# Expert weights as one 96 KB row per partition, loaded mostly two chunks at a time, with a tenth place used once

**Profile.** How to read it: one execution, slowest core, us unless ns; L and a number is a source line. 1 busy time by engine, 2 the same in 40 slices (tenths; PEclk the granted TensorE clock), 3 DMA queues, 4 the chain that set the end, 5 groups by cost and what they waited for, 6 DMA issues and landing times.

```text
span 1297.6 us, 25611 instructions
## 1 busy us (share of the span) xinstructions
PE 1109.6 (86%) x10254; PEld 569.1 (44%) x10255; DVE 357.5 (28%) x1024; ACT 234.7 (18%) x500; POOL 6.3 (0%) x24
## 2 busy tenths in 40 slices
PE   6999999999999979967996888867796688869795
PEld 4777887888863423322332323322231233323231
DVE  2189324422332222211221221211121122212122
ACT  2131235211141111110110111100010011111012
POOL 1000000000000000000000000000000000000000
PEclk9999999999999989998998988988798899999798
DMA  9989431333769999999999999999999999999996
GB/s 393 424 372 376 159 130 65 146 134 130 302 253 395 428 427 427 428 428 428 429 428 428 428 428 429 429 429 428 429 428 429 428 429 428 428 428 428 429 427 266
DMA packets 35491, 476.30 MB, mean 367 GB/s; under 512 B 3900, under 2 KB 5308, under 8 KB 6622
## 3 DMA queue, kind: packets, MB, share of 16 engines
q1 hardware_dynamic: 34048, 474.45, 87.2%
q10 hardware_dynamic: 1406, 1.32, 0.4%
HBM read 473.65 MB, written 2.10 MB: 367 GB/s over the span
## 4 chain that ended last, share of the span: by engine, by line
PE 56%; DMA 39%; DVE 2%; ACT 1%; issue 1%; SPq 0%; ACTq 0%; DVEq 0%
DMA big<-in_w_down 31%; PE bank L1722 15%; PE low L1197 14%; DMA big<-in_w_gu 8%; PE bank L1756 7%; PE low L1426 3%; PE low L1212 2%; PE bank L1684 2%; PE bank L1197 2%; PE bank L1648 1%; ACT h L452 1%; PE bank L1729 1%; PE bank L1229 1%; DMA big<-in_trunk_w 1%; PE bank L1257 1%
## 5 line engine op out<-in xcount | busy, mean ns | idle before, releaser
L1722 PE MATMUL bank<-big,h 128*32 128x512 f32 x2816 | 370.6, 655 | 90.3 <-DMA big<-in_w_gu 87.7
L1722 PEld LDWEIGHTS bank<-big,h 128*32 128x32 f32 x2816 | 83.1, 114 | 317.9 <-issue 179.6
L1756 PE MATMUL bank<-big,h 128*32 128x256 f32 x2816 | 171.3, 392 | 56.2 <-DMA big<-in_w_down 47.3
L1197 PE MATMUL low<-h,big 128*128 128x256 f32 x832 | 184.6, 381 | 0.0
L1197 PEld LDWEIGHTS low<-h,big 128*128 128x128 f32 x832 | 156.5, 190 | 24.7 <-issue 3.2
L452 ACT ACTIVATE h<-h 128x256 f32<-128x256 f32 x44 | 18.3, 416 | 720.1 <-DVE h L1143 720.1
L1756 PEld LDWEIGHTS bank<-big,h 128*32 128x32 f32 x2816 | 88.5, 112 | 126.1 <-DMA big<-in_w_down 51.6
L452 ACT ACT_TABLE_LOAD x68 | 87.2, 1283 | 5.0 <-PE bank L1462 1.7
L1154 DVE TENSOR_TENSOR side<-bank,side 128x512 f32<-128x512 f32 x44 | 30.4, 692 | 202.0 <-PE bank L1756 202.0
L1061 DVE TENSOR_SCALAR side<-iota,work 128x32 f32 (+1 forms) x90 | 17.4, 238 | 225.2 <-issue 225.2
L1082 DVE TENSOR_TENSOR h<-bank,h 128x256 f32<-128x256 f32 x45 | 19.1, 425 | 145.8 <-PE bank L1648 145.8
(11 more groups left out here) (273 smaller groups left out, 728.6 us busy)
## 6 DMA issues: line engine op xcount, KB each, us to landing
big<-in_w_gu SPq DMA_DIRECT2D x128, 2048.0 KB, 25.8
big<-in_w_down SPq DMA_DIRECT2D x64, 2048.0 KB, 27.1
big<-in_trunk_w SPq DMA_DIRECT2D x32, 2048.0 KB, 12.2
x<-in_x_t SPq DMA_DIRECT2D x1, 1024.0 KB, 5.1
out_y_tok<-x SPq DMA_DIRECT2D x4, 256.0 KB, 2.5
big<-in_c_init_t SPq DMA_DIRECT2D x1, 516.0 KB, 29.0
big<-in_rpb SPq DMA_DIRECT2D x1, 512.0 KB, 31.7
out_c_new<-big ACTq DMA_DIRECT2D x1, 512.0 KB
```

Of the source, the lines that this page charges most:

```text
L1197: ins = pe.matmul(to, w[:, k, b * P:(b + 1) * P], src[:, k, :], start=k == 0, stop=k == KD - 1, skip_group_check=half is not None)
L1722: ins = pe.matmul(up_sum(q), mo["xg"][:, k % 2, k // 2, :], up_weights(expert_slot(e, j), i, q), start=False, stop=k == KD - 1, skip_group ...
L1756: ins = pe.matmul(bank[7][q * SLOTS:(q + 1) * SLOTS, 0:QW], mo["actt"][:, k % 2, k // 2, :], down_weights(expert_slot(e, GU_CHUNKS + j), i ...
```

**Starting point.**

| | before |
|---|---|
| time, median of 3 | 1300.0 us (1299.3 to 1302.85) |
| profiled execution: time, span | 1299.38 us, 1297.6 us |
| PE busy | 1109.6 us (86%) |
| DMA queue q1 | 34048 packets, 474.45 MB |
| share of the chain that ended last | PE 56%, DMA 39% |
| loads of w_gu | 128 issues of 2048 KB |
| loads of w_down | 64 issues of 2048 KB |

**Task.**

```python
def _moe(x, lp):
    t = x.reshape(B * L, D)
    logits = (t @ lp['w_router'] + lp['b_router']).astype(jnp.float32)
    top_val, top_idx = lax.top_k(logits, TOP_K)
    gate = jax.nn.softmax(top_val, axis=-1).astype(x.dtype)
...
    def expert_block(args):
        xb, e = args
        hgu = xb @ w_gu[e] + b_gu[e]
        h_glu, h_lin = jnp.split(hgu, 2, axis=-1)
        h_glu = jnp.minimum(h_glu, SWIGLU_LIMIT)
        h_lin = jnp.clip(h_lin, -SWIGLU_LIMIT, SWIGLU_LIMIT)
        act = (h_lin + 1) * (h_glu * jax.nn.sigmoid(SWIGLU_ALPHA * h_glu))
        return act @ w_down[e] + b_down[e]
...
    out = jnp.zeros((T + 1, D), x.dtype).at[slot_tok].add(ys)[:T]
```

**Change tried.** A host-side layout and the load schedule change, with some tiles of the mixer moved to other places so that the space for ten chunks (160 KB per partition) can be had. The two tensors w_gu and w_down become one, in which each partition of an expert has one contiguous row of 96 KB. Most loads cover two neighbouring chunks (32 KB per partition). A tenth place outside the ring of nine takes chunk 0 of expert 0 only, so every other chunk's place shifts by one. A load of two waits until both places are free.

```diff
-EXPERT_RING = 9
+PLACES = 10
+EXPERT_RING = PLACES - 1
+ONCE = PLACES - 1
 PER_EXPERT = 6
 AHEAD = EXPERT_RING - PER_EXPERT
 TURN = 3
+LOADS = [[(0, 1), (1, 2), (3, 2), (5, 1)], [(0, 2), (2, 2), (4, 2)], [(0, 2), (2, 2), (4, 2)]]
+FIRST_LOADS = [[(0, 1), (1, 2), (3, 2), (5, 1)], [(0, 1), (1, 2), (3, 1), (4, 1), (5, 1)]]
+LAST_LOADS = [(0, 2), (2, 2), (4, 1), (5, 1)]
...
         def expert_slot(e, j):
 
-            return (e * PER_EXPERT + j) % EXPERT_RING
+            return (e * PER_EXPERT + j - 1) % EXPERT_RING if e + j else ONCE
+
+        def loads(e):
+
+            return FIRST_LOADS[e] if e < 2 else LAST_LOADS if e == NE - 1 else LOADS[e % TURN]
...
-            def load_expert(e, i, j):
-
-
+            def load(e, i, j, n):
                 slot = expert_slot(i, j)
-                w, at = (w_gu, j) if j < GU_CHUNKS else (w_down, j - GU_CHUNKS)
-                sp.dma_start(expert_ring[:, slot * CHUNK:(slot + 1) * CHUNK],
-                             w[bass.ds(e, 1), at, :, :].rearrange("o p n -> (o p) n")
+                sp.dma_start(expert_ring[:, slot * CHUNK:(slot + n) * CHUNK],
+                             w_expert[bass.ds(e, 1), :, j * CHUNK:(j + n) * CHUNK].rearrange("o p n -> (o p) n")
                              ).then_inc(expert_in[slot], 16)
 
-
-
-            for j in range(PER_EXPERT):
-                if j == PER_EXPERT - 2:
-                    sp.wait_ge(S["merge_read"], 3 * KD)
-                    for ahead in range(AHEAD):
-                        if ahead == AHEAD - 1:
-                            sp.wait_ge(S["state_stored"], 48)
-                        load_expert(1, 1, ahead)
+            sp.wait_ge(S["state_stored"], 48)
+            load(1, 1, 1, 2)
+            for j in (1, 3):
                 sp.wait_ge(S["chunk_used"], N_TRUNK - RING + j + 1)
-                if j == PER_EXPERT - 1:
-                    sp.dma_start(bgu, b_gu).then_inc(S["bgu_in"], 16)
-                load_expert(0, 0, j)
+                load(0, 0, j, 2)
+            sp.wait_ge(S["merge_read"], 3 * KD)
+            load(0, 0, 0, 1)
+            load(1, 1, 3, 1)
+            sp.wait_ge(S["chunk_used"], N_TRUNK - 1)
+            load(0, 0, 5, 1)
+            sp.wait_ge(S["chunk_used"], N_TRUNK)
+            sp.dma_start(bgu, b_gu).then_inc(S["bgu_in"], 16)
+            load(1, 1, 0, 1)
...
-            for j in range(AHEAD, PER_EXPERT):
+            for j in (4, 5):
                 sp.wait_ge(S["chunk_used"], first_passes * PER_EXPERT + (N_TRUNK + j - AHEAD + 1 - PER_EXPERT))
-                load_expert(1, 1, j)
+                load(1, 1, j, 1)
...
-                for j in range(PER_EXPERT):
-
-                    used = j - AHEAD + 1 - PER_EXPERT * (j >= AHEAD)
-                    sp.wait_ge(S["chunk_used"], passes[j < AHEAD] * PER_EXPERT + (N_TRUNK + used))
-                    load_expert(e, i, j)
+                for j, n in loads(i):
+                    last = j + n - 1
+                    used = last - AHEAD + 1 - PER_EXPERT * (last >= AHEAD)
+                    sp.wait_ge(S["chunk_used"], passes[last < AHEAD] * PER_EXPERT + (N_TRUNK + used))
+                    load(e, i, j, n)
...
 def _experts(w, chunks):
 
     e, k, n = w.shape
-    w = w.reshape(e, chunks, k // (chunks * P), P, n).transpose(0, 1, 3, 2, 4)
-    return w.reshape(e, chunks, P, k * n // (chunks * P))
+    w = w.reshape(e, chunks, k // (chunks * P), P, n).transpose(0, 3, 1, 2, 4)
+    return w.reshape(e, P, k * n // P)
...
-        "w_gu": _experts(a["w_gu"][0], GU_CHUNKS),
-        "w_down": _experts(a["w_down"][0], DN_CHUNKS),
+        "w_expert": np.concatenate([_experts(a["w_gu"][0], GU_CHUNKS), _experts(a["w_down"][0], DN_CHUNKS)], axis=2),
```

More of the change, by code:

```diff
@@ L44 @@
 TURN = 3
+LOADS = [[(0, 1), (1, 2), (3, 2), (5, 1)], [(0, 2), (2, 2), (4, 2)], [(0, 2), (2, 2), (4, 2)]]
+FIRST_LOADS = [[(0, 1), (1, 2), (3, 2), (5, 1)], [(0, 1), (1, 2), (3, 1), (4, 1), (5, 1)]]
+LAST_LOADS = [(0, 2), (2, 2), (4, 1), (5, 1)]
 GU_CHUNKS, DN_CHUNKS = 4, 2
-FINAL_SLOT = ((NE - 2) * PER_EXPERT + 3) % EXPERT_RING
+FINAL_SLOT = ((NE - 2) * PER_EXPERT + 3 - 1) % EXPERT_RING
 MOD_GROUPS, MOD_CHUNKS = 3, 4
@@ L69 @@
 MERGES_AHEAD, MERGES_AFTER = [[], [], [], [2, 3]], [[], [], [0, 1], [4, 5, 6, 7]]
-Z = {name: 4 * i for i, name in enumerate(PROJ)}
+Z = {"va": 0, "qm": 4, "km": 8, "vm": 12, "om": 32, "cg": 36, "ka": 40, "qa": 44, "cu": 48}
+Z_BLOCKS = 52
+Z_TAIL = 16
 PAR_WIDTHS = [("norm1", KD), ("norm2", KD), ("b_mod", 48), ("b_in", 60),
@@ L83, with hybrid_layer @@
 N_TAB = T_ALL + 1
-def hybrid_layer(nc, trunk_w, w_gu, w_down, x_t, params, w_gate, b_gate, m_init, k_ctx_t, v_ctx,
+def hybrid_layer(nc, trunk_w, w_expert, x_t, params, w_gate, b_gate, m_init, k_ctx_t, v_ctx,
                  c_init_t, rpb, w_router, b_router, b_gu, b_down, final_g,
@@ L95, in sem @@
             return ctx.enter_context(nc.semaphore(name))
-        big = sb("big", [P, EXPERT_RING * CHUNK])
+        big = sb("big", [P, PLACES * CHUNK])
         ring = big[:, 0:RING * CHUNK].rearrange("p (r c) -> p r c", r=RING)
-        expert_ring = big[:, 0:EXPERT_RING * CHUNK]
+        expert_ring = big[:, 0:PLACES * CHUNK]
         x = sb("x", [P, KD, TOK])
@@ L106, in hybrid_layer @@
         gain = sb("gain", [P, 2, KD, 2])
-        rstd = sb("rstd", [P, TOK])
         ident = sb("ident", [P, P])
@@ L114, in hybrid_layer @@
         first_tab = sb("first_tab", [1, 1], I32)
-        zf = big[:, RING * CHUNK:RING * CHUNK + 4 * len(PROJ) * TOK]
+        zf = big[:, RING * CHUNK:RING * CHUNK + Z_BLOCKS * TOK]
         z = zf.rearrange("p (a b) -> p a b", b=TOK)
         merged = sb("merged", [P, KD, TOK])
-        wgate = sb("wgate", [P, KD, 16])
         bgate = sb("bgate", [MH, 4])
@@ L146, in carve_all @@
             return out
-        tail = carve_all(big[:, RING * CHUNK + 4 * len(PROJ) * TOK:EXPERT_RING * CHUNK],
+        tail = carve_all(big[:, RING * CHUNK + Z_TAIL * TOK:(RING + 2) * CHUNK],
                          [("cinit", [2, MH, P + 1]), ("abias", [NH, L]), ("selrow", [MH, P], MH)])
@@ L174, in hybrid_layer @@
         cond = mf[:, 6 * TOK:7 * TOK].rearrange("p (k c) -> p k c", k=KD)
+        wgate = mf[:, 7 * TOK:7 * TOK + KD * 16].rearrange("p (k c) -> p k c", k=KD)
+        rstd = work[:, 2824 - TOK:2824]
         conv_sq = af[:, 0:4 * TOK].rearrange("p (a b) -> p a b", a=4)
@@ L228, in hybrid_layer @@
         chunk_in = [sem(f"chunk_in{i}") for i in range(RING)]
-        expert_in = [sem(f"expert_in{i}") for i in range(EXPERT_RING)]
+        expert_in = {i: sem(f"expert_in{i}") for i in (0, 1, 2, 4, 5, 6, 7, 8, ONCE)}
         S = {}
@@ L271, in expert_slot @@
         def expert_slot(e, j):
-            return (e * PER_EXPERT + j) % EXPERT_RING
+            return (e * PER_EXPERT + j - 1) % EXPERT_RING if e + j else ONCE
+        def loads(e):
+            return FIRST_LOADS[e] if e < 2 else LAST_LOADS if e == NE - 1 else LOADS[e % TURN]
+        loaded, arrivals = {i: 0 for i in expert_in}, {}
+        for e in range(NE):
+            for j, _ in loads(e):
+                loaded[expert_slot(e, j)] += 16
+                arrivals[e, j] = loaded[expert_slot(e, j)]
         def expert_arrived(eng, turn, e, j):
-            uses = TURN * PER_EXPERT // EXPERT_RING
-            eng.wait_ge(expert_in[expert_slot(e, j)],
-                        turn * (16 * uses) + 16 * ((e * PER_EXPERT + j) // EXPERT_RING + 1))
+            if (e, j) in arrivals:
+                a_turn = arrivals[e + TURN, j] - arrivals[e, j] if e >= TURN and e + TURN < NE - 1 else 0
+                eng.wait_ge(expert_in[expert_slot(e, j)], turn * a_turn + arrivals[e, j])
         def late_bank(t):
@@ L392, in _ @@
                 for i in range(TURN):
-                    later_expert(turn * TURN + i, i)
+                    later_expert(turn * TURN + i, TURN + i)
             for e in range(NE // TURN * TURN, NE):
-                later_expert(e, e % TURN)
+                later_expert(e, e)
             before_last = table(sp, NE - 1 + T_BEFORE, 1, MAX_PASS)
@@ L485, in keep_proj @@
                 for b in range(4):
-                    func(z[:, 4 * i + b, :], bank[2 * (i % 2) + b // 2][:, (b % 2) * TOK:(b % 2 + 1) * TOK],
+                    func(z[:, Z[PROJ[i]] + b, :], bank[2 * (i % 2) + b // 2][:, (b % 2) * TOK:(b % 2 + 1) * TOK],
                          ACT.Identity, bias=pcol("b_in", 4 * i + b)).then_inc(S["proj_kept"], 1)
@@ L523, in late_block @@
                     act.wait_ge(S["block_made"], 3 * (t // 4) + t % 4 + 1)
-                func(z[:, 4 * EARLY + t, :], late_bank(t), ACT.Identity, bias=pcol("b_in", 4 * EARLY + t)
+                func(z[:, Z[PROJ[EARLY + t // 4]] + t % 4, :], late_bank(t), ACT.Identity, bias=pcol("b_in", 4 * EARLY + t)
                      ).then_inc(S["proj_kept"], 1)
@@ L1775, in _ @@
             keep_residual()
-            with pe.Fori(1, NE // TURN) as turn:
-                for e in range(TURN):
+            with pe.Fori(0, NE // TURN - 1) as turn:
```

(5 more changed lines are left out.)

**Predicted.** The prediction took the weight stream to set the end: 1300 + 4.9 (one chunk less queued) + 3 (later gaps) - 6 (larger rows) = 1302 us, range 1293 to 1310 us.

**After the run.** Change in run time: +0.42%.

The changed kernel takes 1304.67 us (1303.17 to 1306.52, 5 runs) against 1299.3 us of the kernel before (1298.15 to 1302.85, 5 runs). The ratio is 1.0042, with a 95% interval of 1.0024 to 1.0060. In a later set of runs on one chip the same kernel took 1306.88 us against 1298.31 us, ratio 1.0066 (1.0047 to 1.0086). It is slower, by 5.4 to 8.6 us.

A forecast was written before the change was run, and what follows sets the result against it.

The forecast's parts named there:

- What bounds the kernel: Where the change acts, the stream of weights sets the end: 428 GB/s at full DMA share, 4.90 us per 2 MB chunk.
- One chunk less ahead of that moment: Before 413 us, expert 2's chunk 3 pairs with chunk 2: fourteen chunks issued, not fifteen; some 10 us dry, +4.9 us.
- The tenth place brings nothing: At the stream's start, the tenth place fills earlier, up to 380.83 us, but that lead is lost in the 413.3 us wait.
- Later gaps: In later experts, two two-pass experts in a row leave short gaps, with two chunks queued instead of three: +3 us.
- Rows of 32 KB: In the weight stream, rows of 32 KB halve some 10 ns fixed cost per 612 ns packet: 0.8% of 870 us, -6 us.
- The way to the other side: Weight stream: fixed packet cost twice as large and no gaps, giving 1292 us; faster by over 0.3% had chance 0.28.

**Why the prediction was right, and which terms were off.**

The main cause, outright: with chunks 2 and 3 of an expert in one load, that load waits for the place of chunk 3, and so for the expert before to use chunk 0 in its last pass; meanwhile the stream of weights, which sets the end, has one chunk less queued and runs dry. With these pairs split and all else as changed, the kernel took 1299.33 us where the changed one took 1306.88 us and the one before 1298.31 us on the same chip.

- **What bounds the kernel.** The forecast was that the weight stream sets the end. Right: behind its last byte the span was 13.7 us before and 14.1 us after. From the moment near 411 us at which the stream starts for good, when the pass that it waits for has used chunk 0 of expert 1, it took 869.9 us before and 877.6 us after.
- **One chunk less ahead of that moment, +4.9 us, after a dry stretch of some 10 us.** Right in mechanism and size: 14 expert chunks were issued ahead of it where there had been 15, the gap was 9.3 us, and no transfer started from 405 to 410 us. Splitting that one pair took the gap to 4.6 us and the stream down by 4.1 us. The time fell by 2.0 us, within an uncertainty as large.
- **The tenth place brings nothing.** Right: with the place and all loads single the time was 1298.56 us against 1298.45 us before. One chunk is loaded sooner, and the stream then waits sooner for the same event.
- **Later gaps, +3 us.** Right in kind and mis-sized: this is the term that was off. With rows of 16 KB in both, pairs made the stream 13.2 us longer than single loads (883.1 against 869.9 us); without the one chunk that is 8.3 us, of which 6.1 us are idle time (the mean share of the 16 DMA engines without a packet, summed over time). The forecast took the queue of two chunks (9.8 us) to be just enough behind a lone expert of two passes and counted gaps only for two such experts in a row. Of the 7.1 us that the stream of the changed kernel stood idle after 425 us, 3.5 us are at 647 us, behind two such experts in a row, close to the forecast; but there were gaps at 499, 943 and 1120 us too, each behind an expert of two passes with one of a single pass ahead of it. The other 2.2 us go with longer packets beside the gaps; why they were longer is open.
- **Rows of 32 KB, -6 us.** Right, and near in size: with the same pairs but rows of 16 KB the stream was 5.5 us longer. The guess of some 10 ns of fixed cost per packet was near: 2 x 613 - 1213 = 13 ns saved for each pair of rows. In a stretch without gaps (960 to 1100 us) the rate rose from 428.5 to 431.6 GB/s, 0.7%, and the forecast's 0.8% for doubled rows gives the same 0.7% with 164 of the 192 chunks in such rows. The Trainium skill, "DMA: Bandwidth & Descriptors", section "Where 436 GB/s comes from", puts the ceiling of the 16 ports into SBUF at 435.2 GB/s; the trace agrees in that no long stretch went above it, and an estimate by that figure is that at most 1.6% was to be had from 428.3 GB/s. The same section says that for transfers from HBM a limit near 358 GB/s binds; this trace does not bear that out: its stream from HBM, with one core at work, ran at 428 GB/s.
- **The sum.** Forecast was +4.9 + 3 - 6 = +2 us. By the profiles it is +4.9 + 8.3 - 5.5 = +7.7 us, which is the 7.7 us measured on the stream. The time itself rose by 5.4 us in the first set of runs and by 8.6 us in the later one. That the first result, 1304.67 us, lay only 2.7 us above the forecast of 1302 us is in part luck: in its profile the stream started 2.8 us earlier than in the one profile of the kernel before.
- **The way to the other side**, a fixed cost twice as large and no gaps (1292 us), did not come: both its conditions failed. With rows of 16 KB and the same pairs the kernel took 1311.42 us, so larger rows did help, but by less than the pairs that they need cost.

**What to carry to other kernels.**

Where one stream of loads sets the end, a larger load is judged by the event that its last place waits for: count the chunks that are queued when that event comes, and compare their time with the distance to the event. Pair only chunks whose places come free together, and keep single the one that waits for the next user; here splitting 20 of 82 pairs took back all the loss. An added place that is used once only moves the stall ahead, if the next wait is tied to compute.

**What the runs showed of the hardware.**

- A DMA packet of 32 KB took 1213 ns and one of 16 KB 613 ns (medians), so doubling the row saves about 13 ns in 1226 (1.1%). With 164 of 192 chunks in doubled rows, the rate rose by 0.7% where there was no gap (431.6 against 428.5 GB/s from 960 to 1100 us).
- A pair as one load with two rows of 16 KB per partition streamed as fast as single loads where no gap was near: 428.8 against 428.5 GB/s from 960 to 1100 us. Beside gaps packets took longer: in the changed kernel the mean for 16 KB was 633 ns from 495 to 515 us and 607 to 612 ns in undisturbed stretches.
- A distance of 96 KB from row to row in memory, where it was 16 KB, did not lower the rate (428 GB/s with all loads single). The Trainium skill, "DMA: Bandwidth & Descriptors", section "Latency and other measured facts", tells of losses in copies between HBM tensors at distances that are large powers of two, from 512 KB on. 96 KB is not one of them, and no run here has such a distance.
- Times of one and the same kernel lay between 1295.7 and 1303.1 us over 25 runs. In the profiles the stream of experts started for good anywhere from 410.0 to 414.2 us. In the two profiles compared first the difference of 2.8 us is there by 25 us, in the first matmuls of the mixer (the second group of 64 with mixer weights starts at 24.90 us before, at 22.12 us after). What decides it is open; the new layout, which moved tiles of the mixer, is not ruled out.
- The granted clock of the last matmuls is worth 3 us: 32 matmuls of one chunk took 3.64 us at 0.50 (1.2 GHz) after TensorE had waited 4.1 us for weights, and 1.93 us at 1.00 (2.4 GHz) after a wait of 3.0 us in the kernel before.
